# Half of the squares of the first norm are added on GpSimd, and two norm sums and a convolution's first step change their place in the gated stages

### Which function is being tuned?

```python
def rms_norm(x, g):
    xf = x.astype(jnp.float32)
    y = xf * lax.rsqrt(jnp.mean(xf * xf, axis=-1, keepdims=True) + EPS)
    return (y * g.astype(jnp.float32)).astype(x.dtype)

def conv_ffn(h, g_norm, w_in, conv_w, conv_b, w_out):
    L = h.shape[1]
    xn = rms_norm(h, g_norm)
    a, b = jnp.split(xn @ w_in, 2, axis=-1)
    ap = jnp.pad(a, ((0, 0), (CONV_W - 1, 0), (0, 0)))
    a_conv = conv_b
    for j in range(CONV_W):
        a_conv = a_conv + ap[:, j:j + L] * conv_w[j]
    return h + (jax.nn.silu(a_conv) * b) @ w_out
```

### What was edited?

First norm: GpSimd adds the squares of chunks 4 to 7 onto those of chunks 0 to 3, in two additions of 128x544, and TensorE sums four chunks instead of eight. Feed-forward norms: the TensorE sum moves from behind the last chunk of slot 0 to behind chunk 1 of slot 1. First slot of the gated stages: ScalarE's table load and first tap, and VectorE's further taps, stand behind the split of the weights of slot 2 instead of ahead of it.

```diff
-SUM_AT = {"in0": ("ffn0", 0, 7), "in1": ("ffn1", 0, 7),
+SUM_AT = {"in0": ("ffn0", 1, 1), "in1": ("ffn1", 1, 1),
           "up0": ("mlp0", 1, 7), "up1": ("mlp1", 1, 7)}
...
             def first_sums():
-                for c in range(KC):
-                    pe.wait_ge(first_sq, c + 1)
-                    mm = pe.matmul(bank(4, 0, T), ones[:, :], oA["sq"][:, c * T:c * T + T], start=c == 0, stop=c == KC - 1)
+                for c in range(4):
+                    pe.wait_ge(first_added, c // 2 + 1)
+                    mm = pe.matmul(bank(4, 0, T), ones[:, :], oA["sq"][:, c * T:c * T + T], start=c == 0, stop=c == 3)
                 mm.then_inc(summed, 1)
...
# ScalarE, slot()
+                first = st.kind == "gated" and isinstance(i, int) and j == 0
                 if st.kind == "gated":
-                    gated_tap(st, i, j)
-                    if j or not isinstance(i, int):
+                    if not first:
+                        gated_tap(st, i, j)
                         gated_hi(st, i, j - 1)
...
                     split(st.slot0 + j + SPL, i, 0, st, turns)
                     split(st.slot0 + j + SPL, i, 1)
+                if first:
+                    act.preload_act_table(ACT.Silu)
+                    gated_tap(st, i, j)
...
             norm_rstd(N["ffn0"])
-            act.preload_act_table(ACT.Silu)
             linear(ST["in0"])
...
             norm_rstd(N["ffn1"])
-            act.preload_act_table(ACT.Silu)
             linear(ST["in1"])
...
# VectorE, slot()
+                first = st.kind == "gated" and isinstance(i, int) and j == 0
                 if st.kind == "gated":
                     gated_a(st, i, j)
-                    if j or not isinstance(i, int):
+                    if not first:
                         gate(st, i, j - 1)
-                    convolve(st, i, j)
-                    if j or not isinstance(i, int):
+                        convolve(st, i, j)
                         gate_rest(st, i, j - 1)
...
                     split(st.slot0 + j + SPL, i, 0)
                     split(st.slot0 + j + SPL, i, 1)
+                if first:
+                    convolve(st, i, j)
...
# GpSimd
+            for i in range(2):
+                pool.wait_ge(first_sq, 6 + 2 * i)
+                to = oA["sq"][:, 2 * i * T:2 * (i + 1) * T]
+                pool.tensor_tensor(to, to, oA["sq"][:, (2 * i + 4) * T:(2 * i + 6) * T], ALU.add).then_inc(first_added, 1)
             pool.wait_ge(vecs_in, 16)
             residual_squares(N["ffn0"], ST["a_o"])
```

More of the change, by code:

```diff
@@ L310, in program @@
         rope_ops, q_roped = sem("rope_ops"), sem("q_roped")
+        first_added = sem("first_added")
         first_sq, a_rope, a_roped, a_ratio = sem("first_sq"), sem("a_rope"), sem("a_roped"), sem("a_ratio")
```

### What did one profiled run look like?

The page is one execution under the profiler, slowest core; times in us unless marked ns, Lnnn a source line. Parts: engine busy times, 40 slices in busy tenths (PEclk is TensorE's granted clock), DMA queues, the critical chain, the costliest instruction groups (busy, mean ns, idle before and its releaser), DMA issues.

```text
span 1252.0 us, 26315 instructions
## 1 busy us (share of the span) xinstructions
PE 1235.3 (99%) x10099; PEld 1181.9 (94%) x10099; DVE 871.1 (70%) x1690; ACT 683.2 (55%) x1329; POOL 140.6 (11%) x142
## 2 busy tenths in 40 slices
PE   7999999999999999999999999999999999999999
PEld 6888999999996789999999889999999899999998
DVE  5888777777666877777677867665664767766543
ACT  5666455554465655555446766554345765555432
POOL 0000400001200031000463004000220002200000
PEclk9999999999999999999999999999999999999999
DMA  8323355534542134454556335555554334554551
GB/s 318 136 102 106 130 172 183 183 126 164 211 147 102 69 116 181 175 177 150 183 218 249 133 122 182 177 193 188 183 186 152 136 104 146 190 194 177 202 172 64
DMA packets 31567, 203.46 MB, mean 163 GB/s; under 512 B 3616, under 2 KB 4640, under 8 KB 10864
## 3 DMA queue, kind: packets, MB, share of 16 engines
q1 hardware_dynamic: 30096, 197.83, 43.9%
q0 software_dynamic: 800, 3.21, 0.7%
q10 hardware_dynamic: 576, 1.11, 0.3%
HBM read 201.09 MB, written 1.05 MB: 161 GB/s over the span
## 4 chain that ended last, share of the span: by engine, by line
PE 92%; DVE 4%; ACT 1%; POOL 1%; issue 1%; DMA 0%; SPq 0%; POOLq 0%; DVEq 0%
PE ps L711 26%; PE ps L712 26%; PE ps L713 26%; DVE w_lo L1782 1%; PE ps L1084 1%; PE ps L1062 1%; PE ps L1116 1%; PE ps L804 1%; PE ps L1101 1%; PE ps L806 1%; PE ps L805 1%; POOL acc L2419 1%; PE ps L926 1%; PE ps L930 1%; POOL sq L2417 1%
## 5 line engine op out<-in xcount | busy, mean ns | idle before, releaser
L1782 DVE TENSOR_TENSOR w_lo<-raw,w_hi 128x1024 fp32r<-128x1024 f32 (+2 forms) x394 | 464.3, 1211 | 95.0 <-ACT w_hi L1306 94.3
L1306 ACT ACTIVATE w_hi<-raw 128x1024 fp32r<-128x1024 f32 (+2 forms) x394 | 379.2, 1002 | 188.9 <-PE ps L713 185.2
L711 PE MATMUL ps<-x_hi,w_hi 128*128 128x256 f32 (+2 forms) x1384 | 399.7, 289 | 9.1 <-DVE w_lo L1782 9.1
L712 PE MATMUL ps<-x_lo,w_hi 128*128 128x256 f32 (+2 forms) x1384 | 393.1, 284 | 0.0
L713 PE MATMUL ps<-x_hi,w_lo 128*128 128x256 f32 (+2 forms) x1384 | 392.5, 284 | 0.0
L711 PEld LDWEIGHTS ps<-x_hi,w_hi 128*128 128x128 f32 x1384 | 261.5, 189 | 13.8 <-issue 12.6
L712 PEld LDWEIGHTS ps<-x_lo,w_hi 128*128 128x128 f32 x1384 | 261.2, 189 | 0.7
L713 PEld LDWEIGHTS ps<-x_hi,w_lo 128*128 128x128 f32 x1384 | 261.3, 189 | 0.0
L711 PE MATMUL ps<-X_x_hi,w_hi 128*128 128x256 f32 (+2 forms) x568 | 162.5, 286 | 0.2 <-DVE X_x_lo L2255 0.2
L712 PE MATMUL ps<-X_x_lo,w_hi 128*128 128x256 f32 (+2 forms) x568 | 161.2, 284 | 0.0
L713 PE MATMUL ps<-X_x_hi,w_lo 128*128 128x256 f32 (+2 forms) x568 | 160.4, 282 | 0.0
(11 more groups left out here) (310 smaller groups left out, 1785.4 us busy)
## 6 DMA issues: line engine op xcount, KB each, us to landing
raw<-in_weights SPq DMA_DIRECT2D x160, 1024.0 KB, 4.8
raw<-in_weights SPq DMA_DIRECT2D x32, 704.0 KB, 3.9
raw<-in_weights SPq DMA_DIRECT2D x4, 832.0 KB, 4.2
E_bias<-in_even_bias POOLq DMA_DIRECT2D x4, 768.0 KB, 8.7
cst<-in_consts SPq DMA_DIRECT2D x1, 1144.0 KB, 5.6
h<-in_tokens ACTq DMA_DIRECT2D x4, 272.0 KB, 6.4
raw<-in_weights SPq DMA_DIRECT2D x2, 512.0 KB, 6.3
out<-h SPq DMA_DIRECT2D x8, 128.0 KB, 4.9
```

The lines of the kernel that those rows point to most:

```text
L711: pe.matmul(target, hi, xs[0], start=start, stop=False)
L712: pe.matmul(target, hi, xs[1], start=False, stop=False)
L1306: act.activation(w_hi[:, to + a:to + b], raw[:, fr + a:fr + b], ACT.Copy).then_inc(hi_made, 1)
L1782: dve.tensor_tensor(w_lo[:, to + a:to + b], raw[:, fr + a:fr + b], w_hi[:, to + a:to + b].bitcast(F32), ALU.subtract).then_inc(lo_made, 1)
```

### How fast was the old version?

| what | value |
|---|---|
| time, median of 3 runs | 1254.0 us (1253.35 to 1254.54) |
| profiled execution: its own time, span of its instructions | 1253.78 us, 1252.0 us |
| TensorE matmul (PE) busy | 1235.3 us (99%) |
| TensorE weight load (PEld) busy | 1181.9 us (94%) |
| VectorE (DVE) busy | 871.1 us (70%) |
| ScalarE (ACT) busy | 683.2 us (55%) |
| GpSimd (POOL) busy | 140.6 us (11%) |
| chain that ended last | PE 92%, DVE 4%, ACT 1%, POOL 1%, issue 1% |
| granted TensorE clock | full in all 40 slices of the span |

### What was expected?

TensorE, busy 99% of the span and carrying 92% of the chain, was taken as the bound. 1.83 + 1.1 = 2.9 us off 1254.0 gave 1251.1 us, between 1249.7 and 1252.6; faster by over 0.2% 0.66, within 0.2% 0.30, slower 0.04.

### What happened to the run time?

The kernel needs nearly the same time, 0.4% less.

| kernel | median | runs |
|---|---|---|
| before | 1253.97 us (1253.35 to 1254.54) | 6 |
| changed | 1249.07 us (1248.50 to 1249.69) | 6 |

The ratio is 0.996 (95% interval 0.995 to 0.997): 4.9 us faster. The span of the profiled execution went from 1252.0 to 1247.2 us.

What follows compares the result with a forecast made beforehand.

Steps and rivals of the forecast that it cites:

- Half of the first sum's matmuls go, 1.83 us off: First norm: sixteen matmuls over eight chunks take 3.67 us of the chain; four chunks need half, so 1.83 us go.
- GpSimd's two additions of 128x544 take 1.6 to 3.6 us each and are most likely in time: First norm: additions end between 17.7 and 21.7 us; TensorE asks at 20.22 us, most likely without waiting, at worst 0.6 us.
- The wait at the two sums is 1.1 us: Gated stages: TensorE waits 1.1 us for GpSimd's last addition in two places; the sum 1.5 us later removes it.
- The new order of the first slot makes the weights of slot 2 early enough and those of slot 3 not too late: Gated stages: slot 2 weights begin about 0.9 us sooner; slot 3's split comes about 0.6 us later, within 0.7 us slack.
- Everything behind moves up with TensorE: All work behind the sums: moves up with TensorE by the 2.9 us saved, with no further term.

Runs made afterwards that it cites:

- the trace with 27: Changed kernel with the sums moved but the first gated slot's old order kept (table load and taps ahead of the split): 1251.82 us, ratio 0.9986.

### Why the forecast had the direction and missed the size

The change made the kernel 4.9 us faster (1253.97 to 1249.07 us; the ratio's interval is 0.995 to 0.997). The main cause is that TensorE, busy 99% of the span, lost work and waits and gained no new wait: the sum of the first norm takes 1.83 us less, and the two sums of the feed-forward norms no longer stop TensorE for GpSimd, which gave 0.7 and 0.9 us. Another 0.75 us came from the pace of TensorE through the second gated stage (the mean distance between the starts of its matmuls), which changed with the place of that stage's sum. These four make 4.2 us that every trace with both parts shows. The forecast was 2.9 us off, 1251.1 us, between 1249.7 and 1252.6 us. Two of its terms were too small: the wait for GpSimd was put at 1.1 us and measured 1.6, and the pace behind the sums was taken as unchanged and gave 0.75.

Point by point:

- *Half of the first sum's matmuls go, 1.83 us off.* Right: the chain has 1.83 us for the sum after and had 3.67 us before. With this part alone the kernel was 1.5 us faster (1253.38 to 1251.92 us).
- *GpSimd's two additions of 128x544 take 1.6 to 3.6 us each and are most likely in time.* Right: they took 1.76 and 2.34 us, ended at 18.85 us, and TensorE asked at 20.23 us. The estimate came from doubling the times of 128x272 additions (0.78 to 1.79 us), but what made those differ did not double. Each addition of 128x544 ended 1.22 us behind the end of a VectorE subtraction of two SBUF inputs that was already running when it started, and the 1.79 us addition of 128x272 ended 0.64 us behind such an end. So the range held in part by luck. The Trainium skill, GPSIMD Engine Reference, section Specifications, says that GpSimd's SBUF interfaces are shared with VectorE and contend with VectorE's instructions of two SBUF inputs. The trace agrees in these ends, and from VectorE's side too: beside an addition that took 0.78 us, a two-input VectorE instruction that had started 0.04 us ahead of it took 1.11 us, where it otherwise took about 0.5.
- *The wait at the two sums is 1.1 us.* This step was mis-sized: 1.6 us went, 0.7 in the first and 0.9 in the second gated stage. The 1.1 us were read from the list of waits, which counts from the end that is recorded for the matmul before. In the first stage it named 0.43 us, while the product matmuls on both sides of the sum started 1.08 us apart before and 0.39 us after, a difference of 0.69 us. Two things are missing from the list. The matmul ahead of the stop has a recorded end 0.28 us behind its start, where the next one could have started after 0.12 us: 0.16 us. And behind the stop the stream starts slowly: the second matmul of the sum came 0.33 us behind the first, where it comes 0.23 us behind it without a stop, so the two are recorded with 0.73 us instead of 0.62: 0.10 us. The Trainium skill, Perfetto Trace Analysis, section Tensor Engine Instruction (MATMUL, LD_WEIGHTS), says that the end of a TensorE instruction is estimated by the profiler and not observed. The trace fits this in the first of the two parts, the 0.16 us.
- *The new order of the first slot makes the weights of slot 2 early enough and those of slot 3 not too late.* Right, and shown by taking it back: with the sums moved but the table load and the taps ahead of the split, TensorE stopped for the weights of slot 2 in both gated stages, which cost 0.95 and 1.1 us, and the kernel took 1251.82 us where the changed one took 1249.28 us on the same chip with 16 idle instructions added at its start. In the changed kernel the rounding of the weights of slot 2 began at 157.41 us instead of 160.20 us. TensorE itself was 1.67 us ahead there (its last matmul of slot 0 started at 154.26 instead of 155.93 us), so the rounding began 1.1 us sooner behind TensorE, where 0.9 was forecast. That of slot 3 began 0.6 us later, as forecast, and its first half was ready 0.8 us (first gated stage) and 0.4 us (second) before TensorE's first matmul of the slot, where 0.7 us had been estimated.
- *Everything behind moves up with TensorE.* This is the step that failed: the sum had no term for a change of the distance between matmuls. Through the second gated stage that distance fell from 120.3 to 119.4 ns, 0.75 us in all, and it did so in all five traces with the sum in slot 1, in none of the five with the sum at the end of slot 0. The order of the first slot does not matter for it, nor the first norm, nor where TensorE's instructions lie: with 16 idle instructions put in to shift them back to their old places the distance stayed at 119.4 ns.
- The first down projection ran at 126.7 ns in the first trace before and at 125.4 ns in the first one after, another 0.7 us of the difference between these two traces. That is no effect of the change that can be shown: the unchanged kernel showed both values in three traces, and the changed one both in two.

The sum of what is shown is 1.83 + 0.7 + 0.9 + 0.75 = 4.2 us. With it the kernel would have taken 1249.8 us, just inside the forecast range. The medians of six runs of each kernel differ by 4.9 us (interval about 3.8 to 6.3 us); in the later runs, on one chip, the changed kernel with the 16 idle instructions took 1249.28 us and the kernel before 1253.38, 4.1 us less (interval 2.5 to 5.6 us). So the last 0.7 us, which took the time out of the range, are not shown to come from the change. They are no more than what the first down projection (0.7 us) and TensorE's start (1.4 us between traces) vary by.

What stays open is why the pace of the second gated stage follows the place of the sum. The traces show where it changes. In all ten, the 48 product matmuls of slot 0 of that stage follow each other at the same distances to 1 ns, 120.2 or 120.3 ns on average. With the sum at the end of slot 0 the slower pace goes on behind it; with the sum in slot 1 the faster one, 119.4 ns, begins right behind it and stays to the end of the stage. A stop of TensorE alone does not make the slower pace: where the old order was kept, TensorE stopped behind the moved sum and still ran at the faster pace from there on. Nor do the other engines start otherwise: in its later slots eleven of the twelve instructions of VectorE and ScalarE start at the same time behind TensorE's first matmul of a slot at either pace (first trace of each kernel), within 0.02 us, and the twelfth, VectorE's first reading of the results near the end of the slot, 0.04 us earlier at the faster pace.

### What carries over to other kernels?

Where TensorE is the bound, the price of a wait in its stream is read from the starts of the matmuls on both sides of it, one further behind it included, against the distance at which the same matmuls follow each other without a wait; the list of waits gives less (1.1 us here for 1.6). When a sum is moved to where its operand is ready, the chain behind it moves too: here its later place would have cost some 2 us at the weights of slot 2 (0.95 and 1.1 us), had the table load and the taps not been put behind their split. For changes of a few tenths of a per cent, pair the matmuls of two traces and look where the lead grows; a lead that grows slowly over a stage is a change of pace, and one more trace of the unchanged kernel tells whether it belongs to the change.

### What did the runs show of the chip that was not expected?

TensorE can run the same stream of matmuls at two paces at the full granted clock (1.00 in both stages in every trace, the level of 2.4 GHz): 126.7 or 125.4 ns (272 columns), settled anew in each execution, and 120.3 or 119.4 ns (256 and 258 columns), which in all ten traces went with the kernel. The Trainium skill, TensorE: Matmul & The Clock Gate, section Back-to-back issue gap, says that in a stream of weight loads and matmuls the distance is set by both; no run here shows which of the two makes the two paces.

Behind a stop TensorE lost another 0.10 us: the distance to the second matmul was 0.33 instead of 0.23 us for the float32 sum, and 0.23 instead of 0.12 us for the products.

TensorE's start varied by more than each of the effects under study but the first sum's: of its first matmuls 13 to 27 came at the slower distance of 0.23 us before it fell to 0.12 us, 18 in the first trace before and 14 in the second one of the changed kernel. Its first 72 product matmuls took 10.3 to 11.7 us, and the unchanged kernel alone took 10.3 to 10.8 us for them in three traces. The traces' records of the granted clock begin where the distance falls, at 13.15 us in the first trace before and at 15.59 us in the trace with 27; a lower clock ahead of them is likely, but no row shows it.
